# Where the rows of the second gate are multiplied, how h is rounded, and when GpSimd starts on the slabs of the channel mixer

## The diff under test

- The eight row slabs of the second gate are loaded ahead of the slabs gate 0, val 0 and gate 1, and multiplied right behind the sum of squares of the second norm, all into bank 2. The sum is copied to `mid`, turned once into bank 3 ahead of tile 1, and read from there ahead of the first down product.
- ScalarE scales and shifts each tile of h once, into `hx`, and writes the high part by a copy of it, one tile behind. VectorE's difference waits for that copy.
- GpSimd starts on its slabs of the channel mixer (from the low part of val 1 on) when all 8 differences of h are done, and no longer after 7.

```diff
@@ -105,11 +105,8 @@
     STREAM += ([("x", _n + 1)] * (_n + 1 < NPRE) + _next[:1] + (_rows(_n - 1) if 1 <= _n < 13 else [])
                + [("xt", _n + 2)] * (_n + 2 < NPRE) + _next[1:])
 NPE = len(STREAM)
-STREAM += [("pw", 0), ("vv", 0), ("vv", 1), ("vv", 2), ("vv", 3)] + SLABS[NPS + 1:SLAB["down", 0]]
-for _s in range(SLAB["down", 0], len(SLABS)):
-    STREAM.append(SLABS[_s])
-    if SLABS[_s][0] == "down" and 1 <= SLABS[_s][1] <= 4:
-        STREAM += _rows(11 + SLABS[_s][1])
+STREAM += [("pw", 0), ("vv", 0), ("vv", 1), ("vv", 2), ("vv", 3)] + SLABS[NPS + 1:SLAB["val", 1]]
+STREAM = STREAM[:-3] + [("row", 5 * KD + _k) for _k in range(KD)] + STREAM[-3:] + SLABS[SLAB["val", 1]:]
 ENTRY = {n: e for e, n in enumerate(STREAM)}
 NR, NS = 12, 8
 
@@ -186,12 +183,6 @@
 BANKS += [(n, 4 + (i + 2) % 4) for i, n in enumerate(_four)]
 _next = 4 + (len(_four) + 2) % 4
 for _n in ([(n, i) for i in range(2, HT) for n in ("gate", "val")] + [("ms3", 0)]):
-    if _n[0] == "gate" and 2 <= _n[1] < 6:
-        BANKS.append((("mid", 10 + _n[1]), _next))
-        _next = 4 + (_next - 3) % 4
-    elif _n == ("gate", 6):
-        BANKS.append((("turned", 5), _next))
-        _next = 4 + (_next - 3) % 4
     BANKS.append((_n, _next))
     _next = 4 + (_next - 3) % 4
 BANK = dict(BANKS)
@@ -209,7 +200,7 @@
     "alr sg_ready u_ready tap first_tap product part qk_in v_in vt_done v_ready low_done state_ready kt_ready sc_ready "
     "o_sq o_scaled oss_ready o_ln o_rstd o_gated o_hi o_lo gate_in gate_ready "
     "mid_added turned_out cent_done cent_sq cent_out var_done gn_ln gn_rstd gn_done gn_silu pin_hi pin_lo pw_out p_hi p_lo "
-    "y_added sq2 sq2_sum ms2_done ln2 rstd2 x2 h2 edge h2_lo scale2_ready "
+    "y_added sq2 sq2_sum ms2_done ln2 rstd2 x2 h2 edge h2_hi h2_lo scale2_ready "
     "conv_in conv_mid conv_done silu_done s_prod s_hi s_lo down_done d_added sq3 sq3_sum ms3_done ln3 rstd3 out_ready x3 out_scalar stored"
 ).split()
 
@@ -500,7 +491,7 @@
 
             for s in range(NPS, len(SLABS)):
                 if s == SLAB["val", 0] + 2:
-                    pool.wait_ge(sem["h2_lo"], KD - 1)
+                    pool.wait_ge(sem["h2_lo"], KD)
                 if HI[s] == "pool":
                     round_hi(s)
                 if LO[s] == "pool":
@@ -909,6 +900,8 @@
                 pe.wait_ge(sem[done], count)
                 last = mean_square(ps[1][:, 0:OUTW], OUTW, m, m == 6, m == 7)
             last.then_inc(sem["ms2_done"], 1)
+            for m in range(5 * KD, 6 * KD):
+                row_part(m, ps[2], m == 5 * KD, m == 6 * KD - 1)
 
             def down(ht):
                 s = SLAB["down", ht]
@@ -924,10 +917,9 @@
                         last.then_inc(sem["slab_done"], 1)
 
             for ht in range(HT):
-                if 2 <= ht < 6:
-                    middle_rows(10 + ht)
-                elif ht == 6:
-                    last_turned(5)
+                if ht == 1:
+                    pe.wait_ge(sem["mid_added"], 13)
+                    row_turned(ps[3][:, 0:8])
                 if ht:
                     project(("gate", ht), front)
                     project(("val", ht), front)
@@ -946,6 +938,8 @@
                                          k == 0, k == KD - 1)
                             if k == KD - 1:
                                 last.then_inc(sem["slab_done"], 1)
+                if ht == 1:
+                    pe.wait_ge(sem["mod_sum"], 6)
                 if ht:
                     down(ht - 1)
             down(HT - 1)
@@ -1230,16 +1224,23 @@
             splits(SLAB["gate", 0] + 4)
             act.wait_ge(sem["ms2_done"], 1)
             rstd(rstd_b[:, 0:OUTW], ps[1][:, 0:OUTW], "ln2", "rstd2", 0, 1.0 / D)
+
+            def rounded(k):
+                act.wait_ge(sem["h2"], k + 1)
+                A(h_hi[:, k, EDGE:OUTW], hx[:, k, EDGE:OUTW], ACT.Copy).then_inc(sem["h2_hi"], 1)
+
             for k in range(KD):
                 act.wait_ge(sem["x2"], k + 1)
-                A(h_hi[:, k, EDGE:OUTW], hx[:, k, EDGE:OUTW], ACT.Identity, scale=scale2[:, k:k + 1], bias=mod[:, 24 + k:25 + k])
                 A(hx[:, k, EDGE:OUTW], hx[:, k, EDGE:OUTW], ACT.Identity, scale=scale2[:, k:k + 1], bias=mod[:, 24 + k:25 + k])\
                     .then_inc(sem["h2"], 1)
-
+                if k != 1:
+                    rounded(max(k - 1, 0))
+            rounded(KD - 1)
+
+            act.wait_ge(sem["row_done"], 6 * KD)
+            A(mid[:, :], ps[2][:, 0:256], ACT.Copy).then_inc(sem["mid_added"], 1)
             for ht in range(HT):
                 splits(SLAB["val", ht] + 4)
-                if 2 <= ht < 6:
-                    pair_out(10 + ht)
                 for i, name in enumerate(("gate", "val")):
                     n = HT * i + ht
                     act.wait_ge(*through((name, ht)))
@@ -1605,7 +1606,7 @@
                 V.tensor_tensor(hx[:, k, EDGE:OUTW], resid[:, k, HALO:W], rstd_b[:, EDGE:OUTW], ALU.mult).then_inc(sem["x2"], 1)
 
             def modulated_lo(k):
-                dve.wait_ge(sem["h2"], k + 1)
+                dve.wait_ge(sem["h2_hi"], k + 1)
                 V.tensor_tensor(h_lo[:, k, EDGE:OUTW], hx[:, k, EDGE:OUTW], h_hi[:, k, EDGE:OUTW].bitcast(F32), ALU.subtract)\
                     .then_inc(sem["h2_lo"], 1)
 
@@ -1634,9 +1635,9 @@
                 modulated_lo(k)
 
             for ht in range(HT):
+                if ht == 1:
+                    row_sum(5, ps[3][:, 0:8])
                 splits(SLAB["val", ht] + 3)
-                if ht == 6:
-                    row_sum(5, bank(("turned", 5))[:, 256:264])
                 b = ht % 2
                 for tap in (1, 0):
                     for i, name in enumerate(("gate", "val")):
```

## What the kernel has to compute

```python
def modulate(h, shift, scale):
    return h * (1.0 + scale[:, None, :]) + shift[:, None, :]
...
def reference(x, c, ada_w, ada_b, ...):
    c_act = jax.nn.silu(c)
    for l in range(DEPTH):                                   # DEPTH = 1
        mod = c_act @ ada_w[l] + ada_b[l]                    # (1024) @ (1024, 6 * 1024)
        sh1, sc1, gt1, sh2, sc2, gt2 = jnp.split(mod, N_MOD, axis=-1)
        ...                                                  # mixer: GLA heads and a convolution group
        y = jnp.concatenate([o, u], axis=-1) @ w_out[l]      # 1024 x 1024
        x = x + gt1[:, None, :] * y

        h = modulate(rms_norm(x, norm2_g[l]), sh2, sc2)      # the second norm
        z = causal_depthwise_conv(h @ w_up[l], ffn_dw_w[l], ffn_dw_b[l])   # 1024 x 5632, width 3
        z_gate, z_val = jnp.split(z, 2, axis=-1)
        x = x + gt2[:, None, :] * ((jax.nn.silu(z_gate) * z_val) @ w_down[l])   # 2816 x 1024
    return rms_norm(x, final_g)
```

## Where the time went without the edit

| what | value |
|---|---|
| time, median of 3 runs | 519.97 us (518.24 to 520.62) |
| the profiled execution, its own time | 519.96 us |
| its span on the slowest core | 518.1 us (cores 512.9 to 518.1) |
| granted clock of the cores, as a share of 2.4 GHz | 0.968 to 0.982 |
| PE busy | 473.4 us (91%) |
| DVE, ACT, POOL busy | 379.6, 261.5, 158.6 us (73%, 50%, 31%) |
| share of the chain that ended last: PE, DVE, ACT, DMA | 74%, 9%, 8%, 6% |

### One profiled run, no edit

How to read it: one execution, slowest core, us unless ns; L and a number is a source line. 1 busy time by engine, 2 the same in 40 slices (tenths; PEclk the granted TensorE clock), 3 DMA queues, 4 the chain that set the end, 5 groups by cost and what they waited for, 6 DMA issues and landing times.

```text
span 518.1 us, 9824 instructions; the slowest of 8 cores (512.9 to 518.1 us)
## 1 busy us (share of the span) xinstructions
PE 473.4 (91%) x3882; PEld 432.3 (83%) x3882; DVE 379.6 (73%) x637; ACT 261.5 (50%) x492; POOL 158.6 (31%) x117
## 2 busy tenths in 40 slices
PE   3478799999999999999988968999999999999993
PEld 0154699988998999988877968899999999999992
DVE  0162757799899998883675668876788888888864
ACT  2251785666767664642692384433334343434334
POOL 0001202111002322112343415434464646464503
PEclk9996899999999999989998979999999999999998
DMA  8999936678677877674248524489765565553002
GB/s 228 321 330 315 292 115 179 159 207 245 184 228 208 241 204 202 164 194 132 83 123 283 169 77 163 128 289 268 263 190 175 192 176 191 175 192 123 1 1 81
DMA packets 28060, 97.05 MB, mean 187 GB/s; under 512 B 3312, under 2 KB 4848, under 8 KB 27760
## 3 DMA queue, kind: packets, MB, share of 16 engines
q1 hardware_dynamic: 28016, 96.43, 61.9%
HBM read 95.37 MB, written 1.05 MB: 186 GB/s over the span
## 4 chain that ended last, share of the span: by engine, by line
PE 74%; DVE 9%; ACT 8%; DMA 6%; issue 2%; SPq 0%; DVEq 0%; ACTq 0%
PE ps L526 22%; PE ps L528 20%; PE ps L527 20%; DVE low L1274 4%; DMA raw<-in_xt 3%; PE ps L555 3%; DMA raw<-in_rows 3%; ACT w_hi L972 2%; PE ps L631 1%; PE ps L569 1%; DVE arena L1406 1%; PE ps L660 1%; ACT h_hi L1235 1%; ACT hx L1236 1%; PE ps L850 1%
## 5 line engine op out<-in xcount | busy, mean ns | idle before, releaser
L526 PE MATMUL ps<-h_hi,w_hi 128*128 128x258 f32 (+1 forms) x576 | 170.5, 296 | 7.5 <-DVE h_lo L1629 3.8
L1274 DVE TENSOR_TENSOR low<-raw,w_hi 128x1024 fp32r<-128x1024 f32 (+1 forms) x99 | 159.9, 1648 | 10.2 <-ACT w_hi L972 10.1
L528 PE MATMUL ps<-h_hi,low 128*128 128x258 f32 (+1 forms) x576 | 166.3, 289 | 0.0
L527 PE MATMUL ps<-h_lo,w_hi 128*128 128x258 f32 (+1 forms) x576 | 166.2, 289 | 0.0
L526 PEld LDWEIGHTS ps<-h_hi,w_hi 128*128 128x128 f32 x576 | 111.6, 194 | 14.4 <-issue 9.1
L528 PEld LDWEIGHTS ps<-h_hi,low 128*128 128x128 f32 x576 | 112.0, 195 | 0.0
L527 PEld LDWEIGHTS ps<-h_lo,w_hi 128*128 128x128 f32 x576 | 111.9, 194 | 0.1
L438 POOL TENSOR_TENSOR low<-raw,w_hi 128x1024 fp32r<-128x1024 f32 x27 | 70.0, 2592 | 122.4 <-ACT w_hi L972 111.4
L972 ACT ACTIVATE w_hi<-raw 128x1024 fp32r<-128x1024 f32 (+1 forms) x104 | 103.5, 1030 | 0.3
L526 PE MATMUL ps<-km_hi,w_hi 128*128 128x256 f32 x288 | 83.3, 289 | 1.9 <-DVE low L1274 1.4
L528 PE MATMUL ps<-km_hi,low 128*128 128x256 f32 x288 | 81.4, 283 | 0.0
(11 more groups left out here) (208 smaller groups left out, 616.6 us busy)
## 6 DMA issues: line engine op xcount, KB each, us to landing
raw<-in_rows SPq DMA_DIRECT2D x48, 512.0 KB, 8.3
raw<-in_wup SPq DMA_DIRECT2D x44, 512.0 KB, 3.7
raw<-in_win SPq DMA_DIRECT2D x24, 512.0 KB, 6.6
raw<-in_wdown SPq DMA_DIRECT2D x22, 512.0 KB, 3.7
raw<-in_xt SPq DMA_DIRECT2D x14, 512.0 KB, 10.2
raw<-in_xp SPq DMA_DIRECT2D x14, 512.0 KB, 3.7
raw<-in_wout SPq DMA_DIRECT2D x8, 512.0 KB, 6.6
resid<-in_xw SPq DMA_DIRECT2D x1, 1152.0 KB, 19.5
```

The costliest lines, as they stand in the source:

```text
L526: mm(dst, wh, xh, start=start, stop=False)
L527: mm(dst, wh, xl, start=False, stop=False)
L528: return mm(dst, wl, xh, start=False, stop=stop)
L1274: V.tensor_tensor(low_of(SLABS[s])[:, 0:n], raw_of(SLABS[s])[:, 0:n], w_hi[SLOT[s]][:, 0:n].bitcast(F32), ALU.subtract).then_inc(sem["lo_d ...
```

## Timing with the edit

The edit saved 0.65% of the run time.

| | before | after |
|---|---|---|
| time, median | 519.97 us (9 runs) | 515.96 us (9 runs) |
| ratio | | 0.9935, 95% interval 0.9916 to 0.9953 |
| span of the slowest core | 518.1 us | 514.1 us (cores 506.0 to 514.1) |

The change makes the kernel 0.65% faster, 4.0 us between the medians, and the interval of the ratio leaves out 1.

A forecast was written before the change was run, and what follows sets the result against it. The prediction took TensorE to bound the kernel behind the second norm. Rows out -5.7, single-row turning +0.4 and the pair ending later +1.0 summed to -4.3 us, so 515.7 us, range 513.3 to 518.6 us.

The forecast's parts named there:

- The rows taken out of the channel mixer, -5.7 us: On TensorE's chain from 322 us on, four row pairs at 1.00 us each and one 1.68 us turning go: -5.7 us.
- The turning of one row, +0.4 us: The change adds on TensorE a turning of a single row, a quarter of the pair turning's instructions: about 0.4 us.
- The norm late by the load of the slab val 1, +2.7 us: Val 1 lands about 3.6 us after the last output slab's use; ScalarE rounds it first, so the second norm ends 2.7 us later.
- Copies in place of a second scaling of each tile of h, -1.1 us: On ScalarE, eight plain copies at about 0.35 us replace scalings at 0.49 us, giving back 1.1 us.
- GpSimd kept apart from the last difference of h, -1.8 us: VectorE's last subtraction of h, 2.20 us beside GpSimd, should take 0.4 us when kept apart: 1.8 us less.
- That these two gains pay fully only if TensorE keeps up: In the first pair of slabs, the 1.1 and 1.8 us pay fully only if TensorE keeps up; its granted clock was 0.67.
- The clock: With rows in the wait TensorE's clock may hold, the pair ending as now or 0.2 us earlier; if it falls, 2.4 later.
- The pair ending 1.0 us later in all: End of the first pair of slabs, taken as 1.0 us later, between 0.2 us earlier and 2.4 us later.
- The strongest way to the other side: Val 1 lands 3 us later still, the clock falls, GpSimd stalls VectorE's first subtractions; nearly all given back, 520.5 us.

## Review

### Why the prediction was right, and which of its terms were off

The main cause first: the kernel is 4.0 us faster because the multiplications of the second gate's rows left a stretch in which TensorE waits only at the very end (1.2 us in all, before and after). From the first down product to the third sum of squares it took 186.62 us before and 180.03 after, 6.6 us less on all cores; the late norm took back 3.2 us in the median, and a shorter first pair of slabs (gate 0 and val 0, multiplied as h becomes ready) returned 1.6. With the rows moved and nothing else changed the kernel took 515.50 us against 518.61 us for the kernel before on the same chip, ratio 0.9931, where that of the whole change is 0.9935.

- **The rows taken out of the channel mixer, -5.7 us: mis-sized, it was -6.6.** The step counted the durations of the four row pairs on the chain, 1.00 us each, and one turning of 1.68 us. A tile with a pair took 9.84 us (from one pair's start at 324.04 us to the next at 333.88), a tile without takes 8.65, as PE's timeline after shows between two gate slabs:

```profile
326.11 0.29 PE L517 MATMUL ps<-h_hi,w_hi 128*128 128x258 f32 x1
...
334.76 0.28 PE L517 MATMUL ps<-h_hi,w_hi 128*128 128x258 f32 x1
```

  So a pair cost 1.19 us, and by the same reckoning the turning of pairs cost 1.78 against 1.68 counted. What the 0.19 us beside a pair's own matmuls consist of was not looked into.

- **The turning of one row, +0.4 us: right in size (0.36 us), but it cost almost nothing.** TensorE waited ahead of the first down product anyway, for the low part of that slab: 1.35 us idle before, 0.87 after, on the slowest cores. From the end of the pair to that product it takes 7.28 us with the turning, 7.22 without it, 0.06 us more.

- **The norm late by the load of the slab val 1, +2.7 us: right in mechanism, too small in size.** The step took 3.6 us from the last use of an output slab to the landing of val 1; it took 3.32 to 6.46 us. Three things meet here: eight buffers are held by rows until the sum of squares is done, the slab val 1 takes the buffer of the last output slab, and ScalarE rounds it ahead of the norm's logarithm. The load landed 3.84 us after that slab's last matmul on the slowest core, and the pair began 3.0 us later there; over all cores 2.5 to 5.6 us later. With that load put one place earlier the pair began at 6.56 us behind the sum of squares instead of 8.88, and the kernel took 512.29 us once where the kernel before took 518.30 once.

- **Copies in place of a second scaling of each tile of h, -1.1 us: right in size, 1.06 us.** The step put a scaling at 0.49 us and a copy at 0.35, from one start to the next. Their full durations, which overlap a little, are 0.59 and 0.40 us, and from the first activation to the end of the last one ScalarE needed 6.92 us instead of 7.98. The Trainium skill, ScalarE: Activation LUTs, section "What ACT_TABLE_LOAD costs", gives 186 ns + 0.833 ns a column for an activation with immediates and 93 ns more for each per-partition pointer operand. By that a copy of 256 columns takes 0.40 us and a scaling with two pointers 0.59 us; the trace agrees with both.

- **GpSimd kept apart from the last difference of h, -1.8 us: the stall did go (0.76 us for the last two differences together instead of 2.20 for the last alone), but GpSimd's later start was not needed for it.** With GpSimd's old start put back, the last two differences still took 0.76 us and the kernel 513.95 us, against 518.61 before. The new order of ScalarE's copies puts the last two differences back to back, and GpSimd comes too late to delay them. That VectorE's subtraction of two SBUF operands waits for the whole of GpSimd's instruction is shown where the order is the old one: in the kernel before, the difference started at 310.64 us, when GpSimd had begun, and ended 2.20 us later, 0.28 us behind GpSimd; with only the rows moved it took 2.17 to 2.21 us. GpSimd's row before:

```profile
310.17 2.39 POOL L438 TENSOR_TENSOR low<-raw,w_hi 128x1024 fp32r<-128x1024 f32 x1 [10.96 <-DVE h_lo L1609]
```

  The Trainium skill, SBUF — State Buffer, section "SBUF: two separate sides", calls the port pair that VectorE and GpSimd share an exclusive lock for the whole instruction; the trace agrees.

- **That these two gains pay fully only if TensorE keeps up: right.** With the moved rows and without the two gains the pair took 8.78 to 8.80 us on three cores at 2.4 GHz; with the gains and without the moved rows it took 8.06 to 8.38 us, mostly at 1.2 GHz; with both it took 6.42 to 6.44 us where the clock held.

- **The clock: left open in the prediction, and it came out both ways.** After 2.7 to 5.8 us of idling three cores multiplied the pair at 2.4 GHz (6.42 to 6.44 us, of which ScalarE is busy for 6.0), the others partly at 1.2 GHz (7.11 to 8.50 us), the three slowest cores among them with 7.4, 8.4 and 8.5 us. The length of the idle time alone does not sort them: 3.20 us went with 8.50 us, 3.69 with 6.44. With val 1 loaded earlier a core that idled for 1.87 us took 7.35 us, one that idled for 2.30 us took 6.44. With 3.3 us of unused matmuls in the idle time, all four cores that can be compared took 6.29 to 6.43 us; but the run with GpSimd's old start, with no such filler, had six of eight cores at 6.43 to 6.44 us. So it is supported and not shown that idling lowers the clock here, and what decides it on a given core stays open. The Trainium skill, TensorE: Matmul & The Clock Gate, section "What's actually happening", says that activity releases a throttled default state; the filled wait, at a granted clock of 1.00 on those four cores, agrees.

- **The pair ending 1.0 us later in all: mis-sized.** The 1.0 us was a choice between 0.2 us earlier (the clock holds) and 2.4 us later (it falls). It ended 1.8 us later in the median of the cores and 2.7 us later on the slowest, where the clock had fallen; where the clock held it ended 0.1 to 1.1 us later. This error and that of the channel mixer offset each other: -6.6 + 0.1 + 1.8 = -4.7 us in the medians, 3.8 us less in the four stages on the slowest core, where 4.3 had been forecast and 4.0 was measured. That the total came out so close is in part luck.

The strongest way to the other side, a load 3 us later still together with a fallen clock and with GpSimd stalling VectorE, did occur in part on one core: there the pair began 5.6 us later and took 7.40 us. Its four stages still took 205.89 us against 208.33 before, for the channel mixer's 6.6 us outweigh even that. A stall from GpSimd's later start is not to be seen: on the slowest core VectorE was idle for 3.79 us behind the differences.

### What to carry to other kernels

Work that TensorE does in a saturated stretch was worth its full time here when it moved into a wait, but ask which buffers its inputs hold until then. Slabs kept for a late use shorten the ring of buffers for the next loads: write down, for the first load whose buffer is freed late, who reads it and what stands behind that reader. Here one load in another place took 3.4 us off the stages, where the change as a whole had taken 4.8. The cost of a foreign operation in a dense stretch is read from the pitch of the tiles with and without it, not from its own duration. And where two things bound a stretch, taking away either alone shows next to nothing: here the pair gave 0.0 and 0.5 us, and 2.4 with both.

### What the runs showed of the hardware that was not expected

- Two differences issued back to back escape the stall behind GpSimd, two with 0.56 us of idling between them do not: 0.76 us for both against 2.20 us for the last.
- After almost equal idle times (2.98 and 2.99 us on two cores) the pair took 6.42 and 7.11 us, at a granted clock of 1.00 and 0.81, so the clock behind a short wait differs from core to core in one execution. Before the change, with 3.8 us of idling, the granted clock over the pair was 0.69 to 0.81, and still the pair took 8.78 to 8.81 us on all cores: TensorE waited 0.20 to 1.15 us in it for the last difference.
- A 512 KB load landed 3.32 us after its buffer came free on one core and 6.46 us on another, in the same execution and at the same place of the program. What made the difference was not tried.
